# Low parts written over the raw weight pieces, six high slots, and expert events one piece later

### What is the reference?

```python
def swiglu(h, w1, w3, w2):
    return (jax.nn.silu(h @ w1) * (h @ w3)) @ w2

logits = (xf @ w_router).astype(jnp.float32) + b_router.astype(jnp.float32)
top_logit, top_idx = lax.top_k(logits, TOP_K)          # 2 of 8
top_w = jax.nn.softmax(top_logit, axis=-1)
...
def expert_block(args):
    toks, e = args
    xb = xf[toks]
    return (jax.nn.silu(xb @ w1[e]) * (xb @ w3[e])) @ w2[e]
...
y = jnp.zeros((n_tok, d), jnp.float32).at[row_tok].add(out.reshape(n_rows, d).astype(jnp.float32) * row_w[:, None])
```

### Which lines change?

The low part is written in place over the raw piece (`w_lo` is the same memory as `w_raw`), and the memory so freed makes six high slots instead of three. The queue of loads therefore waits for TensorE's use of a piece (`split_used`) instead of VectorE's subtraction, except after modulation pieces, which VectorE uses raw. In the expert loop every cast and subtraction stands one piece earlier in its engine's order, seen from the events (silu, gate, turned parts, adding rows). One-block experts turn the gated panel after the first A piece of the next panel instead of after its first B piece, into bank 6, which is free there, and no longer wait for silu before it. In the dense and mixer stages the number of unsplit pieces, the lag of events and the late pieces keep their value of three.

```diff
-RING, SPLIT = 6, 3
+RING, SPLIT = 6, 6
+UNSPLIT = 3
+LAG = 3
+LATE = 3
...
+def turned_bank(blocks, b):
+    return HW1 + 2 if blocks == 1 else HW1 + 2 * b
...
+        w_hi = sb("w_hi", [P, SPLIT, PIECE], F32R)
+        in_place = ExitStack()
+        w_lo = sb("w_lo", [P, RING, PIECE], F32R, scope=in_place)
+        in_place.close()
         w_raw = sb("w_raw", [P, RING, PIECE])
-        w_hi = sb("w_hi", [P, SPLIT, PIECE], F32R)
-        w_lo = sb("w_lo", [P, SPLIT, PIECE], F32R)
...
# SyncE, queue of loads
-                    if i < RING:
-                        sp.wait_ge(piece_used, base + i + 1 + (gap if i < RING // 2 else 0))
-                    elif i < RING + stretch.raw:
-                        sp.wait_ge(split_used, split_base + i - RING + 1 + SPLIT)
+                    old = before.pieces[before.n - RING + i] if i < RING else stretch.pieces[i - RING]
+                    if old[0] == "mod":
+                        sp.wait_ge(piece_used, base + i + 1 - (0 if i < RING else stretch.raw))
+                    elif i < RING:
+                        sp.wait_ge(split_used, split_base + before.split_no[before.n - RING + i] - before.n_split + 1 + SPLIT)
                     else:
-                        sp.wait_ge(piece_used, base + i + 1 - stretch.raw)
-                    load(i % RING, piece, mod_layer if piece[0] == "mod" else layer, expert)
+                        sp.wait_ge(split_used, split_base + stretch.split_no[i - RING] + 1 + SPLIT)
+                    load(stretch.slot(i), piece, mod_layer if piece[0] == "mod" else layer, expert)
...
# ScalarE, one panel of an expert
-                                round_at(7, loads, done)
+                                if blocks == 1:
+                                    gT_part(at)
+                                round_at(8, loads, done)
                                 gate_of(5, done, at, folds)
-                                round_at(8, loads, done)
-                                gT_part(at)
                                 round_at(9, loads, done)
+                                if blocks == 2:
+                                    gT_part(at)
+                                round_at(10, loads, done)
...
-                                for i in (10, 11, 12):
+                                for i in (11, 12, 13):
                                     round_at(i, loads, done)
...
# VectorE, one panel of an expert
-                                rest_at(7, done)
+                                if blocks == 1:
+                                    gT_part(at)
+                                rest_at(8, done)
                                 if packed:
                                     fold_add(0, folds)
-                                rest_at(8, done)
-                                gT_part(at)
                                 rest_at(9, done)
+                                if blocks == 2:
+                                    gT_part(at)
+                                rest_at(10, done)
                                 gate_of(7, done, at, folds)
                                 if last:
                                     return
-                                for i in (10, 11, 12):
+                                for i in (11, 12, 13):
                                     rest_at(i, done)
...
# VectorE, the subtraction
-                                TTn(w_lo[:, i % SPLIT, :], w_raw[:, i % RING, :], w_hi[:, i % SPLIT, :].bitcast(F32),
+                                slot = EXPERT.slot(i)
+                                TTn(w_lo[:, slot, :], w_raw[:, slot, :], w_hi[:, i % SPLIT, :].bitcast(F32),
                                     ALU.subtract).then_inc(piece_used, 1)
...
# TensorE, one panel of an expert
                                 def turn_previous():
-                                    pe.wait_ge(silu_ready, at + 1)
+                                    if blocks == 2:
+                                        pe.wait_ge(silu_ready, at + 1)
                                     turn(at)
 
                                 pe.wait_ge(silu_ready, at)
-                                up(4, "A", 0, done)
+                                up(4, "A", 0, done, turn_previous if blocks == 1 else None)
                                 up(5, "A", 1, done)
                                 pe.wait_ge(gated_ready, at)
-                                up(6, "B", 0, done, turn_previous)
+                                up(6, "B", 0, done, turn_previous if blocks == 2 else None)
                                 up(7, "B", 1, done)
```

More of the change, by code:

```diff
@@ L139, with __init__ @@
 class Stretch:
-    def __init__(self, pieces, raw=0):
-        self.pieces, self.raw = pieces, raw
+    def __init__(self, pieces, raw=0, first_slot=0):
+        self.pieces, self.raw, self.first_slot = pieces, raw, first_slot
         self.loads, self.split_no = [], []
@@ L147, in __init__ @@
         for i, piece in enumerate(pieces):
-            landed[i % RING] += 32 if piece[0] == "branch" and piece[2] == 0 else 16
-            self.loads.append(landed[i % RING])
+            landed[self.slot(i)] += 32 if piece[0] == "branch" and piece[2] == 0 else 16
+            self.loads.append(landed[self.slot(i)])
             self.split_no.append(None if piece[0] == "mod" else n)
@@ L153, in __init__, with slot @@
         self.n_used = self.n - raw
-        assert n % SPLIT == 0
+        assert (n - raw) % SPLIT == 0
+    def slot(self, i):
+        return (self.first_slot + i) % RING
 MOD0 = Stretch(mod_stream())
 MOD0.n_used = MODS - MOD_SHIFT
-MIX = Stretch(mix_stream(), raw=SPLIT)
+MIX = Stretch(mix_stream(), raw=UNSPLIT)
 DENSE_PANELS, _dense = ffn_stream(D_FF, True)
-DENSE = Stretch(_dense, raw=SPLIT)
+DENSE = Stretch(_dense, raw=UNSPLIT, first_slot=MIX.n % RING)
 EXPERT_PANELS, _expert = ffn_stream(D_FFE, False)
-EXPERT = Stretch(_expert)
-assert EXPERT.n % RING == 0
+EXPERT = Stretch(_expert, first_slot=MIX.n % RING)
+assert EXPERT.n % RING == 0 and MOD0.n % RING == 0 and (MIX.n + DENSE.n) % RING == 0
 NP = len(EXPERT_PANELS)
@@ L495, in round_piece @@
                 j = stretch.split_no[i]
-                act.wait_ge(raw_loaded[i % RING], load_base[i % RING] + stretch.loads[i])
-                act.wait_ge(split_used, split_base + j + 1 - (stretch.raw if j < 2 * SPLIT else 0))
-                nc.scalar.copy(w_hi[:, j % SPLIT, :], w_raw[:, i % RING, :]).then_inc(split_hi, 1)
+                slot = stretch.slot(i)
+                act.wait_ge(raw_loaded[slot], load_base[slot] + stretch.loads[i])
+                act.wait_ge(split_used, split_base + j + 1 - (stretch.raw if j < stretch.raw + SPLIT else 0))
+                nc.scalar.copy(w_hi[:, (j - stretch.raw) % SPLIT, :], w_raw[:, slot, :]).then_inc(split_hi, 1)
             def stream(stretch, load_base, split_base, after):
                 for i, piece in enumerate(stretch.pieces):
-                    if piece[0] == "mod" or i < SPLIT:
+                    if piece[0] == "mod" or i < UNSPLIT:
                         continue
                     j = stretch.split_no[i]
-                    after(j - SPLIT)
+                    after(j - LAG)
                     round_piece(stretch, i, load_base, split_base)
-                for j in range(stretch.n_split - SPLIT, stretch.n_split):
+                for j in range(stretch.n_split - LAG, stretch.n_split):
                     after(j)
@@ L565, in route_norms @@
                 high_h(1)
+                ahead(3)
             act.wait_ge(c_loaded, 16)
@@ L877, in rest_of_piece @@
                 dve.wait_ge(split_hi, split_base + j + 1 - RAW_UP_TO.get(split_base, RAW_PIECES))
-                TTn(w_lo[:, j % SPLIT, :], w_raw[:, i % RING, :], w_hi[:, j % SPLIT, :].bitcast(F32),
+                slot = stretch.slot(i)
+                TTn(w_lo[:, slot, :], w_raw[:, slot, :], w_hi[:, (j - stretch.raw) % SPLIT, :].bitcast(F32),
                     ALU.subtract).then_inc(piece_used, 1)
@@ L913, in stream @@
                         continue
-                    if i < SPLIT:
+                    if i < UNSPLIT:
                         continue
                     j = stretch.split_no[i]
-                    after(j - SPLIT)
+                    after(j - LAG)
                     rest_of_piece(stretch, i, split_base)
-                    if j == SPLIT:
+                    if j == UNSPLIT:
                         rest_of_second()
-                for j in range(stretch.n_split - SPLIT, stretch.n_split):
+                for j in range(stretch.n_split - LAG, stretch.n_split):
                     after(j)
@@ L1666, in _ @@
                 second_tile(layer * 2, 0)
-                for i in range(SPLIT):
+                for i in range(UNSPLIT):
                     project_raw(i, 1).then_inc(split_used, 1)
                 for i, piece in enumerate(MIX.pieces):
-                    if piece[0] == "mod" or i < SPLIT:
+                    if piece[0] == "mod" or i < UNSPLIT:
```

(7 more changed lines are left out.)

133 lines of the change are left out of this document (69 added, 64 removed).

### What does the profiler show before the change?

How to read it: one execution, slowest core, us unless ns; L and a number is a source line. 1 busy time by engine, 2 the same in 40 slices (tenths; PEclk the granted TensorE clock), 3 DMA queues, 4 the chain that set the end, 5 groups by cost and what they waited for, 6 DMA issues and landing times.

```text
span 1774.5 us, 21351 instructions
## 1 busy us (share of the span) xinstructions
PE 1690.0 (95%) x7542; PEld 1308.9 (74%) x7543; DVE 1375.2 (77%) x1171; ACT 1025.1 (58%) x823; POOL 36.7 (2%) x40
## 2 busy tenths in 40 slices
PE   6999899999999898999999999999899999999995
PEld 2587758887687766777877778887677777787773
DVE  5686868676786886888888966656588889888887
ACT  1375433433465435777767765454477777777772
POOL 1100010000100000000000000000000000000000
PEclk9999999999999998999999999999999999999998
DMA  9885459774685246999999976666499999999992
GB/s 359 315 319 172 147 181 338 284 261 142 230 296 181 102 167 250 383 379 341 373 330 340 388 287 214 213 213 231 138 371 393 340 374 394 338 369 361 334 386 86
DMA packets 210530, 502.24 MB, mean 283 GB/s; under 512 B 9137, under 2 KB 13409, under 8 KB 210481
## 3 DMA queue, kind: packets, MB, share of 16 engines
q1 hardware_dynamic: 208770, 496.15, 77.6%
q0 software_dynamic: 1712, 5.43, 1.0%
HBM read 500.50 MB, written 1.05 MB: 283 GB/s over the span
## 4 chain that ended last, share of the span: by engine, by line
PE 83%; DVE 10%; issue 5%; DMA 2%; ACT 1%; DVEq 0%; SPq 0%; ACTq 0%
PE ps L1426 20%; PE ps L1428 19%; PE ps L1427 19%; PE ps L1432 5%; PE ps L1433 5%; PE ps L1437 4%; DVE w_lo L1300 3%; PE ps L1880 2%; PE ps L1925 2%; PE ps L1955 1%; PE ps L1871 1%; DMA w_raw<-in_w_mod_mix_dram 1%; DVE gates L1095 1%; DMA w_raw<-in_w_in_dram 1%; DVE w_lo L878 1%
## 5 line engine op out<-in xcount | busy, mean ns | idle before, releaser
L1300 DVE TENSOR_TENSOR w_lo<-w_raw,w_hi 128x2048 fp32r<-128x2048 f32 x333 | 757.8, 2289 | 194.9 <-ACT w_hi L755 192.4
L755 ACT CAST w_hi<-w_raw 128x2048 fp32r<-128x2048 f32 x333 | 634.3, 1910 | 199.5 <-PE ps L1433 101.9
L1426 PE MATMUL ps<-w_hi,actT_hi 128*128 128x512 f32 (+1 forms) x1464 | 584.6, 399 | 38.8 <-DVE w_lo L1300 16.6
L1428 PE MATMUL ps<-w_hi,actT_lo 128*128 128x512 f32 (+1 forms) x1464 | 568.3, 388 | 0.0
L1427 PE MATMUL ps<-w_lo,actT_hi 128*128 128x512 f32 (+1 forms) x1464 | 567.4, 388 | 0.0
L1426 PEld LDWEIGHTS ps<-w_hi,actT_hi 128*128 128x128 f32 x1464 | 277.6, 190 | 110.6 <-DVE w_lo L1300 27.5
L1428 PEld LDWEIGHTS ps<-w_hi,actT_lo 128*128 128x128 f32 x1464 | 277.2, 189 | 57.5
L1427 PEld LDWEIGHTS ps<-w_lo,actT_hi 128*128 128x128 f32 x1464 | 278.0, 190 | 55.4 <-issue 3.3
L878 DVE TENSOR_TENSOR w_lo<-w_raw,w_hi 128x2048 fp32r<-128x2048 f32 x81 | 185.4, 2289 | 92.9 <-ACT w_hi L498 92.7
L498 ACT CAST w_hi<-w_raw 128x2048 fp32r<-128x2048 f32 x81 | 154.4, 1908 | 112.4 <-PE ps L1428 98.9
L1432 PE MATMUL ps<-w_hi,gT_hi 128*128 128x512 f32 x448 | 181.6, 405 | 0.4 <-DVE gT_hi L1327 0.4
(11 more groups left out here) (249 smaller groups left out, 1281.6 us busy)
## 6 DMA issues: line engine op xcount, KB each, us to landing
w_raw<-in_exp_w_dram SPq DMA_DIRECT2D x336, 1024.0 KB, 6.1
w_raw<-in_ffn_w_dram SPq DMA_DIRECT2D x33, 1024.0 KB, 5.2
w_raw<-in_w_mod_mix_dram SPq DMA_DIRECT2D x24, 1024.0 KB, 9.0
w_raw<-in_w_mod_ffn_dram SPq DMA_DIRECT2D x24, 1024.0 KB, 5.8
w_raw<-in_w_gate_dram SPq DMA_DIRECT2D x24, 1024.0 KB, 6.8
w_raw<-in_w_in_dram SPq DMA_DIRECT2D x14, 1024.0 KB, 6.5
w_raw<-in_w_out_dram SPq DMA_DIRECT2D x8, 1024.0 KB, 5.0
w_raw<-in_w_branch_c_dram SPq DMA_DIRECT2D x4, 1024.0 KB, 4.9
```

What stands on the lines that cost most here:

```text
L755: nc.scalar.copy(w_hi[:, i % SPLIT, :], w_raw[:, i % RING, :]).then_inc(split_hi, 1)
L1300: TTn(w_lo[:, i % SPLIT, :], w_raw[:, i % RING, :], w_hi[:, i % SPLIT, :].bitcast(F32), ALU.subtract).then_inc(piece_used, 1)
L1426: MM(to, hi, w_h, start=first, stop=False)
L1428: return MM(to, lo, w_h, start=False, stop=last)
```

### How fast was the old version?

| | |
|---|---|
| measured, median of 3 runs | 1776.98 us (1775.93 to 1778.56) |
| the profiled execution | 1776.31 us, span 1774.5 us |
| TensorE busy | 1690.0 us, 95% |
| VectorE busy | 1375.2 us, 77% |
| ScalarE busy | 1025.1 us, 58% |
| subtractions L1300, experts | 333 of 2289 ns |
| casts L755, experts | 333 of 1910 ns |
| DMA | 502.24 MB, mean 283 GB/s |

### What was expected?

The prediction took TensorE to set the expert loop's pace, 15.2 us a light panel, with the ring of three just too slow and loads nearly at their end. Of 33 us of waits it counted on about 16: 1761 us, range 1738 to 1786.

### What happened to the run time?

Faster: a run takes 0.64% less time than it did.

The kernel with the change took 1766.25 us (median of five runs, 1763.85 to 1768.30), beside 1776.98 us for the kernel before (1774.07 to 1782.07): a ratio of 0.9936, with a 95% interval of 0.9926 to 0.9947. That is 10.7 us, inside the predicted range and 5 us above the predicted 1761.

The account below looks back on a forecast made before the run.

Parts of the forecast that it names:

- the predicted 1761: Whole kernel: forecast time 1761 us, range 1738 to 1786; faster 0.66, the same 0.11, slower 0.23.
- six high slots and later events should take most of the waits away: Expert loop, light experts: most of the loader's 33 us of waits on the low part should go.
- a high slot's 6.9 us: Light experts before: cast 1.91, subtraction 2.29, product 2.72 us hold a slot; ring of three, 13.8 us a panel plus events.
- the earlier turn takes only some small waits on the turned parts: Expert loop: the earlier turn removes some small waits on the turned parts; no size given.
- slots held until the product leave the transfers idle at an expert's change and the loads late after it: Gather and scatter of each expert: three pieces less lookahead, 2 us more per light expert, about 1790 us; slower 0.23.
- the load is nearly at its end: Light panels: six 1.05 MB pieces in 15.2 us need 415 GB/s; at 400 a panel takes 15.7 us.
- the 33 us of waits: Loader's waits on the low part before: 22.0 us before up pieces, 11.1 us before down pieces.
- the predicted 16 us: Expert loop: gain counted on, about half of the 33 us of waits.
- The prediction's case for a slower kernel: Expert changes: transfers idle, loads late, 2 us more for each of seven light experts, about 1790 us; slower 0.23.

### Why was the prediction right in size and wrong in cause?

Light experts are the five with at most 64 tokens; a light panel is measured on TensorE from one pair of down pieces to the next.

**The main cause of the gain is the earlier turn of the one-block experts.** Made alone on the kernel before, it brought 1777.29 us to 1768.51 (ratio 0.9947, interval 0.9934 to 0.9960), 8.8 us; the whole change gave 0.9936, 10.7 us. With the turn put back in the changed kernel, six slots and later events together took 1776.49 us (ratio 0.9997): no gain at all. Before, the turn came after the first B piece, and ScalarE had the turned part in its program ahead of the cast of the second down piece. So turn, turned part, cast (1.91 us), subtraction (2.29), gate and the next subtraction (2.29) stood in one line, 8.00 us from the turn to the next up piece, and with the 8.31 us of up products from there to the next turn a light panel took 16.30 us. The earlier turn opens that line.

**That six high slots and later events should take most of the waits away: this step failed.** The prediction read a high slot's 6.9 us (cast, subtraction, product), times two rounds of a ring of three, plus events, as just too slow for a panel of 15.2 us. The durations were right and the conclusion was not: the two rounds make 13.8 us, less than 15.2, and the events that were to fill the difference had no price. With six slots, low parts in place and everything else as before, the kernel took 1777.25 us (ratio 1.0001) and a light panel still 16.3 us; with the later events on top, but the turn late, 1776.49 us. A ring that nearly accounts for an interval is not thereby the brake; the program order of ScalarE accounted for it exactly. That VectorE's low part ended TensorE's wait said which engine came last, not what had held that engine up. The Trainium skill's page "PSUM — Partial Sum Buffer", section "Engine vs sequencer instructions", calls the queues of ScalarE and VectorE strict FIFO. The trace agrees: the cast of the second down piece began at 1426.12 us, right behind the turned part at 1425.84, and with six slots it still did (1441.25 behind 1440.97), with 8.00 us from the turn to the next up piece in both.

**That the earlier turn takes only some small waits on the turned parts: the same step, from the other side.** The waits of TensorE that name the turned parts are indeed small, 2.6 us in the expert loop before (830 to 1774 us). The cost of the late turn stood in the waits for low parts, which its turned part delays through the order of ScalarE.

**That slots held until the product leave the transfers idle at an expert's change and the loads late after it: this did not come.** After an expert's start the first panel was among the fastest, 15.13 to 15.15 us in all five light experts. The rate of the loads does dip at an expert's change, to 250 GB/s, but it dipped to 235 before, and over three experts its mean rose from 364 to 367 GB/s. With a quarter of a light panel's products left out, so that slots came back earlier, the second to fourth panels took about 15.96 us and the loads 9.3 us to land instead of 8.0. In these panels lookahead is not what limits the changed kernel.

**That the load is nearly at its end: right, and sized well.** The prediction put a panel at 15.7 us for 400 GB/s. In the third and fourth intervals of light experts it was mostly 15.97 us, 6.29 MB at 394 GB/s. With an eighth fewer bytes the kernel took 1752.56 us in a single run, with most light panels at 15.13 us, so some 11 to 14 us of what the order sets free is held back by the rate of the loads. The Trainium skill's page "DMA: Bandwidth & Descriptors", section "Measured (HBM→SBUF, 128 partitions, SWDGE, issued from GpSimd)", gives 425 GB/s for a transfer of 16 MB with the other core of the pair idle; no stretch of 16 us read here held that rate with the 1 MB loads that SyncE issues, the highest mean being 402.

**The late gate was not in the sum.** One piece later than before, the gate of an expert's last panel comes behind a subtraction more, and the last turn has nothing else to wait behind: the last step took 9.02 us instead of 7.95. With that gate alone put ahead again the kernel took 1762.32 us (ratio 0.9912, interval 0.9895 to 0.9930).

**Six slots and later events serve each other.** Casts and subtractions one piece earlier, with the earlier turn, on three slots took 1836.87 us: the two-block expert rose from 216.6 to 253.1 us, as silu came behind casts that had no slot. With the earlier turn but without the later events a light panel took about 16.05 us on three slots and 16.03 on six, held by a second line: the casts of the down pieces stand behind silu, and the gate and the next subtraction behind those. On six slots the later events bring it to 15.15, until after one or two panels the loads set the pace; the late gate takes 1.1 us of it back. Beside the turn alone, the rest of the change is worth about 2 us, which the intervals (0.9936 against 0.9947) do not tell from nothing; with the gate put ahead it is about 6 us (0.9912). That the time came near 1761 all the same is in part luck: the 33 us of waits were summed rightly, whatever caused them, and about half was left to the loads as a guess, while the gain was booked to the wrong part; of the predicted 16 us 10.7 came, and the waits for low parts fell by 9.3. The prediction's case for a slower kernel also spoke of seven light experts; there are five, and the two heavy ones, at 17.06 us before and 16.99 after, had little to give.

### What carries over to other kernels?

When an engine's interval is constant to a hundredth of a microsecond, follow one round of it in the timeline, instruction by instruction, before blaming a buffer: a cast that stands behind an event in program order waits for that event, however many slots are free. A part of a change should be tried alone on the kernel before: here one of three parts, the turn, carried most of the gain, the six slots did nothing alone, and the later order was 3% slower without the six slots. When an order is shifted in a loop, look at the last round by itself, where nothing follows to hide a later event.

### What did the runs show of the hardware?

The loads of 1 MB pieces settled at about 394 GB/s over whole panels, and stayed there when slots came back earlier: the time to land rose from 8.0 to 9.3 us and the rate did not. Writing the low part over the raw piece cost VectorE nothing; a subtraction took 2289 ns either way.
